# Decoder layer: adaLN products on 32-column tiles, later constants and caches, longer gather rings, a shorter end of a block, samples as a unit

### Which function is being tuned?

```
sh1,sc1,g1,sh2,sc2,g2 = split6(silu(c) @ w_ada + b_ada)      # 9 rows of c, w_ada 1024 x 6144
h  = RMSNorm(x)*(1+sc1)+sh1
q,k,v,p,ga,gb = split(h @ w_in)
A  = sliding_window_attention(q, k, v)                        # window 128, sinks, caches for the samples
B  = multi_scale_pool(p)
x  = x + g1 * ((sigmoid(ga)*(A@w_branch_attn) + sigmoid(gb)*(B@w_branch_pool)) @ w_out)
h2 = RMSNorm(x)*(1+sc2)+sh2
sc = (h2 @ w_q) . sub_keys                                    # 8 heads x 2 halves x 128 keys
expert, gate = top 16 of 256 candidate sums of the two halves' top 16     # per token and head
act = gelu(h2 . u_tab[expert])                                # 128 experts a token, rows of 1024
y  = x + g2 * sum(gate * act * v_tab[expert])
```

### Which lines change?

The adaLN product puts its eight partial products over the contraction on four tiles of 32 columns, two on each, into four groups of 32 partitions; a matmul with four stacked small identities adds the groups while it turns the rows. The constants other than the identities, the pooling weights and the caches are fetched after the third adaLN product. The second pass moves later by two to six steps, and its squares, mean, root and normalization stand in steps of their own. The gather rings get four more buffers each from unit 18, where the second pass has left two weight buffers free. A new block's sums wait for the scaling of the old ones alone, and the fold goes to other banks, one group later. The samples become a place of their own, number 27 of 33, in the order of gathers, dots, gates and products. Cut to its core:

```diff
-U_RING, V_RING = 6, 6
-AT_A, AT_B, AT_O2, AT_NORM, AT_H2N, AT_PQ = 8, 16, 24, 32, 35, 36
+RING_ROWS, MORE_ROWS = 6, 4
+MORE_UNIT = 18
+SAMPLES_AT = 27
+PLACES = UNITS + 1
+AT_A, AT_B, AT_O2, AT_SK, AT_SS, AT_MEAN, AT_NORM, AT_H2N, AT_PQ = 8, 16, 26, 36, 37, 38, 39, 41, 42
 HW = 64
...
+        if m == 1:
+            plan += [(("rows", 0, h), "A") for h in both]
...
+def ring_table(rows, first, more_from, more):
+
+    queue, buf, before, landing, used = [(i, None) for i in range(first)], [], [], [], {}
+    for r in range(rows):
+        if r == more_from:
+            queue = [(first + i, None) for i in range(more)] + queue
+        i, last = queue.pop(0)
+        queue.append((i, r))
+        used[i] = used.get(i, 0) + 1
+        buf.append(i)
+        before.append(last)
+        landing.append(16 * used[i])
+    return buf, before, landing
...
-        sp.dma_start(ident, consts[:, 0:P]).then_inc(ident_loaded, 16)
+        sp.dma_start(kc[:, 0:K_IOTA], consts[:, 0:K_IOTA]).then_inc(ident_loaded, 16)
...
+        wait_filled(pool, ("ada_rows", 2))
+        pool.dma_start(kc[:, K_IOTA:], consts[:, K_IOTA:K_FOLD]).then_inc(consts_loaded, 16)
         pool.dma_start(wpool, w_pool[0].rearrange("g c e -> c g e")).then_inc(small_loaded, 16)
         pool.dma_start(k0[0:S, :], cache_k[0, :, 0].rearrange("b h e -> b (h e)")).then_inc(small_loaded, 16)
-        pool.dma_start(kc[:, P:], consts[:, P:K_FOLD]).then_inc(consts_loaded, 16)
-        pool.dma_start(halves_on, consts[:, K_FOLD:K_END]).then_inc(fold_loaded, 16)
...
+        wait_filled(pool, ("skT", 0, 3))
+        pool.dma_start(halves_on, consts[:, K_FOLD:K_END]).then_inc(fold_loaded, 16)
...
-        def u_gathers(u, q):
-            if q == 0:
-                pool.wait_ge(routed, u + 1)
-            for r in range(u * TOPK + q * GS, u * TOPK + (q + 1) * GS):
-                b, i = slot(r)
-                if r >= U_RING:
-                    pool.wait_ge(u_used, r - U_RING + 1)
-                gather(peer_u, u_rows[r % U_RING], eidx[:, b, i:i + 1], u_landed[r % U_RING])
-
-        def v_gathers(u, q):
-            for r in range(u * TOPK + q * GS, u * TOPK + (q + 1) * GS):
-                b, i = slot(r)
-                if r >= V_RING and r % 2 == 0:
-                    pool.wait_ge(v_used, r - V_RING + 2)
-                gather(peer_v, v_rows[r % V_RING], eidx[:, b, i:i + 1], v_landed[r % V_RING])
-
-        for u in range(2):
+        def index_of(p, r):
+            if p == SAMPLES_AT:
+                t = r - sample_row(0)
+                return idx_s[:, t:t + 1]
+            b, i = slot(unit_at(p))
+            i += r - row(unit_at(p), 0)
+            return eidx[:, b, i:i + 1]
+
+        def u_gathers(p, q):
+            if q == 0 and p == SAMPLES_AT:
+                pool.wait_ge(sample_routed, 1)
+            elif q == 0:
+                pool.wait_ge(routed, unit_at(p) + 1)
+            if (p, q) == (MORE_UNIT, 0):
+                wait_filled(pool, ("pq", 15, 1))
+            for r in quarter(p, q):
+                if u_before[r] is not None:
+                    pool.wait_ge(u_used, u_before[r] + 1)
+                gather(peer_u, u_rows[u_buf[r]], r, index_of(p, r), u_landed[u_buf[r]])
+
+        def v_gathers(p, q):
+            for r in quarter(p, q):
+                if v_before[r] is not None and r % 2 == 0:
+                    pool.wait_ge(v_used, v_before[r] + 2)
+                gather(peer_v, v_rows[v_buf[r]], r, index_of(p, r), v_landed[v_buf[r]])
...
-                v_gathers(u, q)
-                u_gathers(u + 2, q)
-
-        pool.wait_ge(sample_routed, 1)
-        for q in range(4):
-            v_gathers(UNITS - 2, q)
-            for t in range(2 * q, 2 * q + 2):
-                r = UNITS * TOPK + t
-                pool.wait_ge(u_used, r - U_RING + 1)
-                gather(peer_u, u_rows[r % U_RING], idx_s[:, t:t + 1], u_landed[r % U_RING])
-        for q in range(4):
-            v_gathers(UNITS - 1, q)
-            if q == 0:
-                pool.wait_ge(routed, UNITS)
-            for t in range(2 * q, 2 * q + 2):
-                gather(peer_v, sample_v[t], idx_s[:, t:t + 1], sample_v_landed)
+                v_gathers(p - 2, q)
+                u_gathers(p, q)
+        for p in range(PLACES - 2, PLACES):
+            for q in range(4):
+                v_gathers(p, q)
...
-            act.wait_ge(rows_folded, b + 1)
-            if b:
-                act.wait_ge(y_stored, 16 * b)
-            act.activation(y_rows.rearrange("p (a b) -> p a b", a=2), psum[:, 0:2, :], ACT.Copy).then_inc(y_ready, 1)
+            out = y_rows.rearrange("p (a b) -> p a b", a=2)
+            if b == 0:
+                for h in range(2):
+                    copy(("rows", 0, h), out[:, h, :], bank(("rows", 0, h)))
+                act.wait_ge(emptied_by_act, turn[("rows", 0, 1)])
+                act.nop().then_inc(y_ready, 1)
+                return
+            act.wait_ge(rows_folded, b)
+            act.wait_ge(y_stored, 16 * b)
+            act.activation(out, psum[:, 4:6, :], ACT.Copy).then_inc(y_ready, 1)
 
...
-            if AT_O2 <= k < AT_O2 + C:
-                n = k - AT_O2
+            if AT_O2 < k <= AT_O2 + C:
+                n = k - AT_O2 - 1
                 act.wait_ge(x1_ready, n + 1)
                 act.activation(squares1[:, n, :], xT[:, n, half(1)], ACT.Square).then_inc(squares_ready, 1)
+            if k == AT_SK:
+                subkeys(1)
             if k == AT_NORM:
-                subkeys(1)
                 second_root(1)
             if k == AT_H2N:
                 for b in range(2, NB + 1):
@@ -725,31 +784,40 @@
...
-                dve.wait_ge(x1_ready, n + 1)
-                if n >= 2:
-                    dve.wait_ge(squares_ready, C + n)
-                    add_squares(squares1, n - 1, slice(0, late[1]))
+            if AT_O2 + 3 <= k < AT_O2 + C + 2:
+                c = k - AT_O2 - 2
+                dve.wait_ge(squares_ready, C + c + 1)
+                ins = dve.tensor_tensor(squares1[:, 0, :], squares1[:, 0, :], squares1[:, c, :], ALU.add)
+                if c == C - 1:
+                    ins.then_inc(square_sum_ready, 1)
+                else:
+                    link(ins)
+            if k == AT_MEAN:
+                mean_squares(2, 1)
             if k == AT_NORM:
-                dve.wait_ge(squares_ready, 2 * C)
-                dve.tensor_tensor(squares1[:, 0, :], squares1[:, 0, :], squares1[:, C - 1, :], ALU.add).then_inc(square_sum_ready, 1)
-                mean_squares(2, 1)
-            if k == AT_NORM + 1:
                 normalize(3, half(1))
                 modulate_samples(24)
...
-            dve.wait_ge(v_used, (b + 1) * SLOTS)
+            dve.wait_ge(v_used, row(PH * b + PH - 1, TOPK))
             if b:
-                dve.wait_ge(rows_folded, b)
+                dve.wait_ge(y_ready, b)
             for i in range(4):
...
-        for u in range(UNITS):
-            if u % PH == 2 and u > PH:
-                scale_sums(u // PH - 1)
-            if u == 2 * PH:
+        for p in range(PLACES):
+            if p % PH == 2 and PH < p < 28:
+                scale_sums(p // PH - 1)
+            if p == 2 * PH:
                 wait_emptied(dve, ("h2n", NB, 1))
             for q in range(4):
-                dots(u, q)
-                if q == 0 and u:
-                    coefficients(u - 1)
-                if u + 2 < UNITS:
-                    route_unit(u + 2, q)
-                late_work(4 * u + q)
-            if u == 19:
+                dots(p, q)
+                if q == 0 and p - 1 == SAMPLES_AT:
+                    sample_coefficients()
+                elif q == 0 and p:
+                    coefficients(unit_at(p - 1))
+                if p + 2 < SAMPLES_AT:
+                    route_unit(p + 2, q)
+                elif p + 2 < PLACES and p + 2 > SAMPLES_AT:
+                    route_unit(unit_at(p + 2), q)
+                late_work(4 * p + q)
+            if p == 19:
                 dve.wait_ge(sample_rows_loaded, 16 * PH)
                 for part in range(4):
                     route_samples(part)
-            if u == 22:
+            if p == 22:
                 spread_samples()
-            if u == 24:
+            if p == 24:
                 dve.wait_ge(sample_turned, 1)
                 dve.tensor_copy(idx_s, psum[:, 6, 0:S])
                 dve.tensor_copy(gate_s, psum[:, 6, S:2 * S]).then_inc(sample_routed, 1)
+            if p == SAMPLES_AT + 3:
+                dve.wait_ge(sample_x_used, 2)
+                dve.wait_ge(sample_out_ready, 2)
+                out, add = g2s_rows[0:S].rearrange("p (a b) -> p a b", a=2), xs_rows[0:S].rearrange("p (a b) -> p a b", a=2)
+                link(dve.tensor_tensor(out, psum[0:S, 6:8, :], out, ALU.mult))
+                dve.tensor_tensor(out, out, add, ALU.add).then_inc(sample_y_ready, 1)
...
-            end(product(begin(("ada_rows", i))[0:9, :], [(scT[:, k, :], w[:, k, :]) for k in range(8)]))
```

(172 more changed lines are left out.)

93 lines of the change are left out of this document (34 added, 59 removed).

### Where does the old version spend its time?

The page is one execution under the profiler, slowest core; times in us unless marked ns, Lnnn a source line. Parts: engine busy times, 40 slices in busy tenths (PEclk is TensorE's granted clock), DMA queues, the critical chain, the costliest instruction groups (busy, mean ns, idle before and its releaser), DMA issues.

```text
span 2018.8 us, 19410 instructions
## 1 busy us (share of the span) xinstructions
PE 1379.0 (68%) x7019; PEld 677.7 (34%) x7019; DVE 1108.1 (55%) x2614; ACT 257.1 (13%) x488; POOL 1093.1 (54%) x1066
## 2 busy tenths in 40 slices
PE   5799889998687766555887555555565555654577
PEld 2256746757344443232443111121111112111122
DVE  4111324137865665756466676667777765776521
ACT  2012531112111100111111000001000000100020
POOL 2100000005766657567477777757777775777772
PEclk9899899899798978778898667777666777678899
DMA  9422332469999989979699999989999998999994
GB/s 273 110 88 94 107 83 85 156 241 332 354 380 401 357 339 382 367 279 393 247 384 379 406 406 409 401 332 408 358 408 405 406 399 326 407 406 402 409 372 171
DMA packets 196264, 639.19 MB, mean 317 GB/s; under 512 B 21856, under 2 KB 23188, under 8 KB 196042
## 3 DMA queue, kind: packets, MB, share of 16 engines
q0 software_dynamic: 154992, 550.65, 70.6%
q1 hardware_dynamic: 41178, 87.30, 12.8%
HBM read 634.09 MB, written 3.59 MB: 316 GB/s over the span
## 4 chain that ended last, share of the span: by engine, by line
POOL 36%; PE 31%; DMA 13%; issue 13%; DVE 4%; ACT 2%; DVEq 0%; SPq 0%; POOLq 0%; ACTq 0%
POOL arena L491 36%; PE psum L1153 16%; DMA arena<-in_peer_v,arena 6%; PE psum L1453 5%; PE psum L1214 4%; DMA arena<-in_peer_u,arena 4%; DMA arena<-in_w_ada 2%; ACT arena L540 1%; PE psum L1462 1%; DVE arena L1044 1%; DMA arena<-in_x_sample 1%; PE psum L1507 1%; ACT arena L591 1%; PE psum L1241 1%; PE psum L1465 0%
## 5 line engine op out<-in xcount | busy, mean ns | idle before, releaser
L1453 PE MATMUL psum<-arena 64*64 64x512 f32 x4096 | 672.6, 808 | 490.9 <-DMA arena<-in_peer_v,arena 488.3
L1044 DVE CUSTOM_DVE_ANT_0 arena<-arena 128x1024 f32<-128x1024 f32 x512 | 624.4, 1225 | 455.4 <-DMA arena<-in_peer_u,arena 441.7
L491 POOL DMA_INDIRECT arena<-in_peer_u,arena x520 | 529.2, 1018 | 315.7 <-issue 154.5
L491 POOL DMA_INDIRECT arena<-in_peer_v,arena x520 | 538.3, 1035 | 277.4 <-issue 148.3
L1453 PEld LDWEIGHTS psum<-arena 64*64 64x64 f32 x4096 | 204.8, 178 | 934.5 <-issue 931.2
L1153 PE MATMUL psum<-arena 128*128 128x264 f32 (+3 forms) x1812 | 470.9, 419 | 44.3 <-DMA arena<-in_w_ada 19.5
L1153 PEld LDWEIGHTS psum<-arena 128*128 128x128 f32 (+1 forms) x1812 | 323.0, 184 | 186.4 <-issue 105.4
L540 ACT ACTIVATE arena<-psum 128x256 f32<-128x256 f32 (+10 forms) x217 | 89.5, 442 | 558.9 <-PE psum L1153 384.0
L676 ACT ACTIVATE arena<-arena 128x16 f32<-128x16 f32 x32 | 6.9, 217 | 879.4 <-DVE arena L1044 879.3
L1214 PE MATMUL psum<-arena 128*128 128x512 f32 (+3 forms) x240 | 88.5, 530 | 1.6 <-DVE arena L802 1.6
L780 DVE TENSOR_TENSOR arena<-psum,arena 128x36 f32<-128x36 f32 x12 | 2.4, 196 | 117.5 <-PE psum L1176 117.5
(11 more groups left out here) (196 smaller groups left out, 777.9 us busy)
## 6 DMA issues: line engine op xcount, KB each, us to landing
arena<-in_w_ada SPq DMA_DIRECT2D x12, 2048.0 KB, 9.8
arena<-in_w_in SPq DMA_DIRECT2D x10, 2048.0 KB, 10.6
arena<-in_peer_wq SPq DMA_DIRECT2D x8, 2048.0 KB, 9.5
arena<-in_peer_u,arena POOLq DMA_INDIRECT x520
arena<-in_peer_v,arena POOLq DMA_INDIRECT x520, 6.7
arena<-in_w_out SPq DMA_DIRECT2D x4, 2048.0 KB, 14.0
arena<-in_w_branch_attn SPq DMA_DIRECT2D x4, 1024.0 KB, 11.6
arena<-in_w_branch_pool SPq DMA_DIRECT2D x2, 2048.0 KB, 10.7
```

The costliest lines, as they stand in the source:

```text
L491: pool.indirect_dma_start(out=row, out_offset=None, in_=table[0], in_offset=bass.IndirectOffsetOnAxis(ap=index, axis=0)).then_inc(landed, 16)
L1044: dve.tensor_tensor_reduce(row, row, h2n[b], 1.0, 0.0, ALU.mult, ALU.add, acts[:, u % 2, r % TOPK:r % TOPK + 1]).then_inc(u_used, 1)
L1453: ins = pe.matmul(psum[i * HW:(i + 1) * HW, 2 * g + h, :], diags[n % 4][ps, k + i, :], v_rows[(r + i) % V_RING][ps, h * 512:(h + 1) * 512] ...
```

### What were the times without the change?

| | |
|---|---|
| time before | 2025.64 us (median of 3) |
| the profiled execution | 2020.82 us, its span 2018.8 us |
| TensorE busy | 1379.0 us (68%) |
| VectorE busy | 1108.1 us (55%) |
| GpSimd busy | 1093.1 us (54%) |
| DMA | 639.19 MB, mean 317 GB/s |
| of it gathers, u and v, 520 each | 550.65 MB on the software queue |
| chunks of w_ada | 12 of 2048 KB, 9.8 us from issue to landing |
| chunks of w_in, of peer_wq | 10 of 2048 KB, 10.6 us; 8 of 2048 KB, 9.5 us |
| first gather on the chain of waits | from 467.66 us |
| last landing of v rows on it | ends at 1990.81 us |
| in the first 110 us | constants 1953 KB, the two caches 508 KB each (landing 54.1 and 34.9 us after issue) |

### What did the forecast say?

TensorE was taken as the limit up to about 467 us, with one long DMA wait, then gathers filling the DMA engines. Savings of 54 + 60 + 16 = 130 us take 2025.6 to about 1896 us, range 1862 to 1942.

### Faster or slower?

Faster: a run takes 5.8% less time than it did.

The changed kernel took 1909.16 us (median of 4 runs, 1903.88 to 1913.8) against 2027.14 us for the kernel before (median of 4 as well): 0.942 of the time, 95% interval 0.9384 to 0.9456.

The account below looks back on a forecast made before the run.

Parts of the forecast that it names:

- The start: First stage, ahead of the gathers: gathers start about 54 us earlier, from reordered loads and shorter adaLN products.
- a chunk of w_ada that no longer lands behind the constants: Fourth adaLN chunk, first stage: lands in about 10 us instead of holding the chain 36.78 us, some 27 us less.
- the eight products behind the first load: adaLN products, first stage: 5 us gained each, the last four waiting for 2 MB chunks; some 27 us, not 40.
- The rate: adaLN products on four tiles: 16 matmuls expected at 1.92 us instead of 6.98 us, 5 us gained per product.
- The gathering stage: Second stage, 1523 us against about 1412 us at 408 GB/s: about 110 us are dips, 60 us taken back.
- The step that failed: Gather stream's dips: 19 us lost at the norm, 20 at the first block's end, 9 at 1300-1350 us.
- Longer rings: Gather stream from unit 18: ten buffers ride over the remaining dips, counted within the 60 us taken back.
- The end: Samples behind the last unit, 1950-2000 us at 276 GB/s: as a unit inside the stream they save about 16 us.
- The prediction's rival: Ordered gather queue: samples at place 27, later norm and scores stall it; about 2045 us, slower by over 0.5% 0.04.
- The sum: Whole kernel: 54 + 60 + 16 = 130 us, taking 2025.6 us to about 1896 us.

### Why the prediction came out nearly right

The main cause of the gain is that the gathers of expert rows, which fill the DMA engines for three quarters of the time, begin 54.6 us earlier: 413.1 us instead of 467.7 in the chain of waits, of 107 us between the two profiled executions (118 us between the medians, 2027.1 to 1909.2, 0.942 of the time). Two parts make the start earlier. With the constants and caches fetched at the start again the kernel took 1942.9 us, 33.8 more; with the adaLN products on 9 columns again 1935.6 us, 26.4 more. These differences and those below are between medians of separate sets of runs; by the ratios to the kernel before, each is 2 to 6 us higher.

- **The start was forecast 54 us earlier, and was 54.6.** The split was 27 us for a chunk of w_ada that no longer lands behind the constants, and 27 for the eight products behind the first load. Measured by the first dot product (466 us before, 412 after), late constants with products on 9 columns give 22 us (444) and 32-column tiles with early constants 19 (447); each alone leaves the other to hold the chain, and only both give 54. The first four products gained more than was counted: with the chunks in time, 6.98 us each became 1.9 (3.6 for one, at a granted clock of 0.50 after 4.9 us of idle time), one behind the other ahead of the first projection, which moved from 82.8 to 43.9 us; on 9 columns these four alone put the projections off by 18 us. The eight behind them gained less, 14 us with all products on 9 columns again: a chain piece of 16.7 us for the chunks now lies among the last four. The late constants also let the first load of samples land 5.6 us earlier (13.9 instead of 19.5 us), which the forecast didn't have. So that the sum came out within 1 us is partly luck. The rate was read from matmuls of another shape in the same trace (16 on 64x64 tiles in 1.92 us), and held. The Trainium skill, on the page TensorE: Matmul & The Clock Gate, section "Why this matters for your kernels", tells to put outputs of few columns into distinct groups of 32, which then run side by side; this case's trace agrees, 3.7 to 1 with four groups (6.98 / 1.90).
- **The gathering stage was forecast to give back 60 us of its gaps; it gave 40.** The step that failed is that the ends of blocks and the norm each cost what their gap in the stream showed. With the first block's end put back alone the time was 1908.7 us, with the two later ends 1912.6, with the norm's steps moved together 1907.9: none clear of the measurement's width. With the second pass near its old steps it was 1916.4 us, 7 more. TensorE's waits for VectorE in that part fell from 52.7 to 20.5 us in sum, and a single one put back (16.6 us at the first block's end) is 9 us in the start of the twelfth unit of gathers and 2 us in that of the nineteenth. One of them stayed, 16.2 us for the normalized rows, with 285 GB/s between 850 and 900 us: VectorE does the normalization in one piece, and to spread the steps around it changed nothing that the time shows.
- **Longer rings were said to ride over gaps from the eighteenth unit on.** From there to the place of the samples they hardly do: with six rows that stretch took 386 us instead of 384. Just behind it they ride over one gap, where TensorE spreads the samples' rows: 290 GB/s with six rows and 409 with ten between 1630 and 1650 us, some 6 us (an estimate from these rates). In all the kernel with six rows took 1931.1 us, 22 more, and the larger part comes elsewhere: at the end, when only v rows are gathered, six rows have 11 to 13 gathers issued in 20 us where ten have 17, and the last dot product is followed by 67 us instead of 57. This part was mis-read, and it was worth more than all changes to the blocks' ends.
- **The end was forecast 16 us shorter, by samples inside the stream.** Behind the last landing 12.4 us went (28.0 to 15.6), and the place of the samples did it: with the samples behind the last unit it is 25.7 us, 13.87 of them their matmuls in a row, and with six rows 15.8. But the whole gained nothing by it: with the samples last the kernel took 1901.6 us, 7.6 less (2 less by the ratios, and the intervals overlap). Inside, they open a gap of their own (346 and 374 GB/s between 1700 and 1800 us, where the kernel with samples last has 405 and 408), some 12 us by these rates (an estimate). The change moved a cost from the end into the stream, where it was no smaller; the forecast left out the second half of this step. The ten rows save their 11 us between the last dot product and the last landing. The prediction's rival, that the samples inside and the later norm stall the gathers so much that the earlier start is lost, has the right place and far too high a price.

The sum was 130 us, the medians gave 118: the start was sized right in sum, the stream 20 us too high, the end 4 us too high, and the rings' part near the end was not seen. What stays open is the rest: the single reversals of the gathering stage that cost anything (six rows 22, the second pass 7, the later blocks' ends 3) add up to some 33 us, and to some 46 by the ratios, with a width of several us each, and which of the waits between VectorE and TensorE hides which was not tried in pairs.

### What carries over to other kernels?

A stream that fills the DMA engines ends when it starts, plus its bytes: first move its start. In front of such a stream, order the loads by who needs them first, and measure a product's saving together with the load that feeds it, since either alone hides behind the other. A wait seen beside a gap in the stream need not be its price: undo it alone before counting it; and size a ring for the stretch in which it is the only one in use.

### What did the runs show of the hardware?

GpSimd's issue of a gather can be held up by a dot product that VectorE is running. An issue takes 0.94 us by itself. Rows of VectorE and GpSimd from the changed kernel's timeline (start us, us, engine, line, operation, out<-in, idle time before):

```profile
1701.93 1.29 DVE L1121 CUSTOM_DVE_ANT_0 arena<-arena 128x1024 f32<-128x1024 f32 x1
1701.97 0.94 POOL L543 DMA_INDIRECT arena<-in_peer_u,arena  x1 [0.30 <-issue]
...
1703.16 1.22 DVE L1121 CUSTOM_DVE_ANT_0 arena<-arena 128x1024 f32<-128x1024 f32 x1
1703.21 1.97 POOL L543 DMA_INDIRECT arena<-in_peer_u,arena  x1 [0.30 <-issue]
...
1705.45 1.21 DVE L1121 CUSTOM_DVE_ANT_0 arena<-arena 128x1024 f32<-128x1024 f32 x1
1705.49 1.99 POOL L543 DMA_INDIRECT arena<-in_peer_u,arena  x1 [0.30 <-issue]
...
1707.78 0.94 POOL L543 DMA_INDIRECT arena<-in_peer_u,arena  x1 [0.30 <-issue]
```

The first three issues begin just after a dot product has. The second and the third end 0.80 and 0.82 us behind its end, not much less than the length of a free issue; the fourth, with no dot product running, takes 0.94 us. The first was not held, and there the dot product took 1.29 us instead of 1.22. Of the changed kernel's 1040 issues 96 take over 1.4 us, and 95 of them begin while a dot product runs. With 0.9 to 1.1 us of it left an issue takes 1.80 us in the mean (30 issues), with 0.3 to 0.5 us left 1.17 us (56), and with none running 0.95. At 0.94 us and the 0.30 us between issues a gather costs GpSimd 1.24 us, while at 408 GB/s its 524288 bytes take 1.29 us (worked out), so a few held issues in a row show as missing bandwidth: where VectorE catches up with its dot products, 1690 to 1710 us, it is busy for 18.99 of 20 us, and GpSimd works on 14 gathers, where with the samples last it works on 17. The Trainium skill, on the page SBUF — State Buffer, section "Who interferes with whom", states that a VectorE instruction with two SBUF inputs contends with a GpSimd instruction that reads SBUF. The trace agrees: the dot product has two such inputs, and the gather reads its row numbers from SBUF. The other kernels agree as well. Between 1700 and 1800 us the changed kernel has 13 issues over 1.4 us and moves 346 GB/s in the first half of that time. With six rows it is 12 and 354 GB/s, with the second pass near its old steps 10 and 367, with the first block's end put back 7 and 377, with the norm's steps together 5 and 386, with the later ends put back 4 and 388, and with the samples last 1 and 405. Over the whole kernel the count separates nothing, 70 to 98 with the samples inside and 75 with them last. That the held issues make the gap of the samples is argued from these rows and was not tried by itself.
